# Order of the tensors in on-chip memory: where the split weights, their inputs and the ring of raw weights begin

**Profile.** How to read it: one execution, slowest core, us unless ns; L and a number is a source line. 1 busy time by engine, 2 the same in 40 slices (tenths; PEclk the granted TensorE clock), 3 DMA queues, 4 the chain that set the end, 5 groups by cost and what they waited for, 6 DMA issues and landing times.

```text
span 1764.0 us, 24804 instructions
## 1 busy us (share of the span) xinstructions
PE 1738.5 (99%) x9330; PEld 1471.1 (83%) x9330; DVE 1362.8 (77%) x1284; ACT 1126.3 (64%) x1135; POOL 134.1 (8%) x103
## 2 busy tenths in 40 slices
PE   9999999999999999999999999999999999999998
PEld 7898888899778888888888888888888878888886
DVE  3776555655689888898898888988988888965565
ACT  4654445455477777777777777777777774545443
POOL 0000000000131000000000000000000104600000
PEclk9999999999999999999999999999999999999999
DMA  9744665563499999999999999999999985446550
GB/s 296 258 162 152 214 198 182 167 191 121 133 336 391 386 382 391 355 396 386 360 394 368 379 393 362 384 392 356 394 381 365 396 297 192 143 146 200 190 188 27
DMA packets 260212, 502.86 MB, mean 285 GB/s; under 512 B 15084, under 2 KB 101669, under 8 KB 259774
## 3 DMA queue, kind: packets, MB, share of 16 engines
q1 hardware_dynamic: 252160, 474.67, 75.3%
q0 software_dynamic: 7072, 26.69, 4.8%
q10 hardware_dynamic: 926, 0.76, 0.1%
HBM read 494.18 MB, written 12.65 MB: 287 GB/s over the span
## 4 chain that ended last, share of the span: by engine, by line
PE 89%; DVE 6%; DMA 2%; ACT 1%; issue 1%; POOL 1%; SPq 0%; POOLq 0%; DVEq 0%; ACTq 0%
PE psum L638 23%; PE psum L641 23%; PE psum L640 23%; PE psum L944 8%; PE psum L946 4%; DVE psum L2558 2%; PE psum L1284 1%; DMA ring<-in_w_in 1%; PE psum L829 1%; DVE wl L1933 1%; PE psum L797 1%; ACT wh L1432 1%; PE psum L780 1%; PE psum L768 1%; PE psum L769 1%
## 5 line engine op out<-in xcount | busy, mean ns | idle before, releaser
L1933 DVE TENSOR_TENSOR wl<-ring,wh 128x2048 fp32r<-128x2048 f32 x441 | 1009.2, 2291 | 175.8 <-ACT wh L1432 174.3
L1432 ACT ACTIVATE wh<-ring 128x2048 fp32r<-128x2048 f32 x450 | 862.4, 1917 | 213.4 <-PE psum L638 164.8
L638 PE MATMUL psum<-wh,xT 128*128 128x512 f32 (+1 forms) x1104 | 420.6, 381 | 1.5 <-DVE wl L1933 1.3
L641 PE MATMUL psum<-wh,xT 128*128 128x512 f32 (+1 forms) x1104 | 413.7, 375 | 0.0
L640 PE MATMUL psum<-wl,xT 128*128 128x512 f32 (+1 forms) x1104 | 413.5, 375 | 0.0
L638 PE MATMUL psum<-wh,wnh 128*128 128x512 f32 x672 | 265.5, 395 | 0.1
L640 PE MATMUL psum<-wl,wnh 128*128 128x512 f32 x672 | 262.5, 391 | 0.0
L641 PE MATMUL psum<-wh,wnl 128*128 128x512 f32 x672 | 262.5, 391 | 0.0
L638 PEld LDWEIGHTS psum<-wh,xT 128*128 128x128 f32 x1104 | 207.8, 188 | 40.6 <-issue 2.9
L641 PEld LDWEIGHTS psum<-wh,xT 128*128 128x128 f32 x1104 | 207.8, 188 | 38.6
L640 PEld LDWEIGHTS psum<-wl,xT 128*128 128x128 f32 x1104 | 208.1, 188 | 35.8
(11 more groups left out here) (361 smaller groups left out, 1478.2 us busy)
## 6 DMA issues: line engine op xcount, KB each, us to landing
ring<-in_w_moe SPq DMA_DIRECT2D x336, 1024.0 KB, 6.6
ring<-in_w_dense SPq DMA_DIRECT2D x33, 1024.0 KB, 5.4
ring<-in_w_in_ab SPq DMA_DIRECT2D x14, 1024.0 KB, 11.2
ring<-in_w_in_cd SPq DMA_DIRECT2D x12, 1024.0 KB, 5.4
ring<-in_w_gate SPq DMA_DIRECT2D x11, 1024.0 KB, 5.4
ring<-in_w_up SPq DMA_DIRECT2D x11, 1024.0 KB, 5.6
ring<-in_w_down SPq DMA_DIRECT2D x11, 1024.0 KB, 4.9
ring<-in_w_in SPq DMA_DIRECT2D x6, 1024.0 KB, 8.1
```

The source lines that it names most:

```text
L638: last = pe.matmul(o, a[0], b_[0], start=first, stop=False)
L641: return pe.matmul(o, a[1], b_[0], start=False, stop=final)
L1432: act.activation(upper_half[i], ring[:, u_, :], ACT.Copy).then_inc(hi_ready[s_], 1)
L1933: dve.tensor_tensor(lower_half[i], ring[:, u_, :], upper_half[i].bitcast(F32), ALU.subtract)\
```

**Timings so far.**

- time, median of 3 runs: 1765.91 us (1765.25 to 1768.67)
- span of the profiled execution: 1764.0 us
- TensorE busy: 1738.5 us (99%)
- VectorE busy: 1362.8 us (77%)
- ScalarE busy: 1126.3 us (64%)
- chain of waits that ends last: PE 89%, DVE 6%, DMA 2%
- stretch 1100 to 1400 us (experts): TensorE busy 300.00 us, VectorE 267.39, ScalarE 225.20; granted TensorE clock 1.00; DMA share 1.03, 380 GB/s
- weight units: splits by ScalarE / by VectorE: 450 of 1.917 us / 441 of 2.291 us
- expert units of 1 MB / dense ones: 336 / 66
- the load queue's waits from 500 to 1400 us: 736.2 us, 317 times, all for VectorE's lower half (a ring slot coming free)

**Computes.**

```python
# layer 0: two mixers, then a dense SwiGLU;  layer 1: two mixers, then experts
y = x @ w_in                                   # 1024 x 3672 (layer 0), 1024 x 3080 (layer 1)
x = _layernorm(ALPHA * x + mix, ...)
ffn = (jax.nn.silu(x @ w1) * (x @ w3)) @ w2    # dense: 2816 wide
for e in range(8):                             # experts: 3584 wide, top 2 of 8 for each token
    y = y + _swiglu(x, w1[e], w3[e], w2[e]) * combine[..., e:e + 1]
# layer 2: attention and a convolution, then a dense SwiGLU of 2816
h = h + (jax.nn.silu(u @ w_gate) * (u @ w_up)) @ w_down
```

**Patch.** The allocations that matter change their order. No instruction, size or semaphore changes. An allocation begins at the next multiple of 32 bytes. By the sizes and this order, the tensors begin at these bytes modulo 512 in each partition:

| tensor | before | after |
|---|---|---|
| xT (inputs' halves) | 128 | 0 |
| wh[0], wl[0] | 128, 128 | 0, 0 |
| wh[1], wl[1] | 128, 128 | 128, 128 |
| wh3, wl3 | 320, 256 | 256, 256 |
| wnh, wnl | 128, 384 | 128, 256 |
| ring, x, u, y | 128 | 0 |

```diff
+        wnh = sb("wnh", [P, KT * NARROW], F32R)
+        rel = sb("rel", [33, 2, H])
+        ngc = sb("ngc", [P, 2, 8])
+        xT_both = sb("xT", [P, 2, KT, T], F32R)
+        xTh, xTl = xT_both[:, 0], xT_both[:, 1]
+        wh0 = sb("wh0", [P, UW], F32R)
+        wl0 = sb("wl0", [P, UW], F32R)
+        wi = sb("wi", [P, TT, 8])
+        topi = sb("topi", [P, 16], U32)
+        wh1 = sb("wh1", [P, UW], F32R)
+        wl1 = sb("wl1", [P, UW], F32R)
+        entry = sb("entry", [P, 4, 3], I32)
+        fold = sb("fold", [16, 8])
+        rstd_t = sb("rstd", [P, 8])
+        third_at = nc.sbuf_base
+        pr = sb("pr", [P, 2, 512])
+        pT = sb("pT", [P, 2, 512])
+        wh3 = nc.alloc_sbuf_tensor_at("wh3", [P, UW], F32R, offset=third_at)
+        third_low_at = nc.sbuf_base
+        tq = sb("tq", [P, 4, T])
+        nr = sb("nr", [P, TT, 512])
+        wl3 = nc.alloc_sbuf_tensor_at("wl3", [P, UW], F32R, offset=third_low_at)
+        wnl = sb("wnl", [P, KT * NARROW], F32R)
         ring = sb("ring", [P, UNITS, UW])
         x = sb("x", [P, TT, D])
         u = sb("u", [P, TT, D])
-        wh = sb("wh", [P, 2, UW], F32R)
-        wl = sb("wl", [P, 2, UW], F32R)
-        xT_both = sb("xT", [P, 2, KT, T], F32R)
-        xTh, xTl = xT_both[:, 0], xT_both[:, 1]
-        wnh = sb("wnh", [P, KT * NARROW], F32R)
-        wnl = sb("wnl", [P, KT * NARROW], F32R)
         lnw = sb("lnw", [P, 2, D])
...
-        upper_half = [wh[:, 0, :], wh[:, 1, :], wh3[:, :]]
-        lower_half = [wl[:, 0, :], wl[:, 1, :], wl3[:, :]]
+        upper_half = [wh0[:, :], wh1[:, :], wh3[:, :]]
+        lower_half = [wl0[:, :], wl1[:, :], wl3[:, :]]
```

More of the change, by code:

```diff
@@ L162, in build @@
         ones = sb("ones", [P, P])
-        rel = sb("rel", [33, 2, H])
         bias = sb("bias", [P, H, T])
@@ L166, in build @@
         gnorm = sb("gnorm", [P, P])
-        fold = sb("fold", [16, 8])
+        half = sb("half", [P, 8])
         cw = sb("cw", [P, 4, 32])
[L169 to L172, removed]
         tk = sb("tk", [P, 4, T])
@@ L181, in build @@
         kiT = sb("kiT", [P, T])
-        wi = sb("wi", [P, TT, 8])
         score_at = nc.sbuf_base
@@ L186, in build @@
         lg = sb("lg", [P, 2, 512])
[L187 to L190, removed]
         gnat = sb("gnat", [P, TT, T])
         gT = sb("gT", [P, 2, T])
-        ngc = sb("ngc", [P, 2, 8])
         ga_at = nc.sbuf_base
@@ L197, in build @@
         small = sb("small", [P, 256])
-        rstd_t = sb("rstd", [P, 8])
-        topi = sb("topi", [P, 16], U32)
         trip_i = sb("trip_i", [1, 1], I32)
-        half = sb("half", [P, 8])
         cur = sb("cur", [P, 4])
         row_at = sb("row_at", [P, 4], I32)
-        entry = sb("entry", [P, 4, 3], I32)
         entry_at = sb("entry_at", [P, 1], I32)
```

**Effect.** Run time went up by 0.58%.

The changed kernel takes 1776.25 us (median of 4 runs, 1775.38 to 1777.36) against 1766.16 us for the kernel before, measured beside it: a ratio of 1.0058, 95% interval 1.0044 to 1.0073. The profiled execution has a span of 1773.5 us against 1764.0 us, so 9.5 us more. The instructions are the same 24,804 in the same order, two lines further down in the file (L638 before is L640 after).

A forecast was written before the change was run, and what follows sets the result against it. TensorE, busy 99%, was taken to bound the kernel almost everywhere. Gains of 5.6 us (expert units) and 2.2 us (dense units) give 7.8, less a little for waits at stage edges: 1765.9 - 7.4 = 1758.5 us, range 1753.5 to 1768.

The forecast's parts named there:

- What bounds the kernel, and where the change acts: Almost everywhere: TensorE bounds, busy 99%; the change acts only through the rate at which matmuls follow each other.
- which property of the address makes a unit slow: Experts' stage: the third pair, slow at 320 and 256, becomes fast at 256; 112 units at 0.05 us, 5.6 us less.
- The other side: Pairs with another remainder than the input halves are slow, two of three after: 1773.7 us; chance of over 0.2% slower 0.16.
- The dense up projections: Third pair's units there become as fast as the others: 22 of 66 dense units at about 0.10 us, 2.2 us less.
- The other engines would take nothing back: Experts' stage: VectorE (267 us of 300) has room, the load queue mostly waits for free slots; neither takes the gain back.

**Why the prediction was wrong.**

**What bounds the kernel, and where the change acts: right.** The prediction said that TensorE bounds the kernel and that the change can act only through the distance between the starts of its matmuls. TensorE is busy without a gap in the experts' stage in both kernels, and this stage went from 952.99 to 963.49 us, against 9.5 us of the whole span (1764.0 to 1773.5).

**The step that failed: which property of the address makes a unit slow.** The prediction saw that with three pairs of weight halves in turn one unit in three was slower (231 ns a matmul against 227 in the experts' stage), rightly gave it there to the third pair, whose halves began at 320 and 256 modulo 512 while the others began at 128, and concluded that the third pair would be fast at 256 and nothing else would change, 5.6 us less in that stage. It took the remainder as a property of the weight half alone. What counts is how the weight half lies against the input half that the same matmuls read. In the experts' stage a matmul follows the last after 226.7 ns where the two begin at the same remainder modulo 256, and after 231 to 235 ns in the mean where they are 64 or 128 bytes apart. In the kernel before, the inputs' halves, the hidden halves and two weight pairs all agreed modulo 256, and only the 112 units of the third pair did not. In the changed kernel the inputs are at 0 and the pairs at 0, 128 and 256, so the second pair doesn't agree (64 up units); and the hidden halves, at 128 and 256, disagree with each other, so that all 112 down units are slow. The third pair gained in its up units (2.1 us less, settling at 227 ns instead of 231), and its down units became slower still (235 ns, 1.6 us more).

**The main cause, shown.** The change puts operands of the same matmuls 128 bytes apart modulo 256, and TensorE's matmuls then follow each other more slowly. With the second weight pair alone moved from 128 to 0, where the inputs are, the experts' stage lost 6.6 of the 10.5 us (956.89 us), and the kernel took 1772.41 us. With only the upper hidden half moved modulo 256 (from 128 to 0), that stage lost 6.2 us (957.25), and the kernel took 1769.55 us. With all of them at 0 (the lower hidden half at 256) it lost 15.5 us, which also does away with the third pair's slow units of the kernel before, and the kernel took 1760.19 us, 0.9966 of the kernel before. The other way round, moving nothing but the inputs' halves by 128 bytes modulo 256 in the kernel before cost 12.1 us in that stage and gave 1775.71 us, nearly the time of the whole change. With the ring alone put back, nothing was regained (1778.03 us).

**The other side, named but priced too low in chance.** The sentence on how the time could end on the other side, that a pair is slow when it has another remainder than the inputs, was the right mechanism in the experts' stage, and its time, 1773.7 us, was 2.6 us short. That it came so near is partly luck. It counted two slow pairs of three, the second and the third; but 256 bytes away is as good as equal there, and in the up projections only the second was slow. It left out the down projections, whose two hidden halves the change pulls apart (from 128 and 384 to 128 and 256), so that there all three were slow. The two errors partly offset each other. The table of remainders shows that pull. The step could have been taken from it: before, every fast unit of the experts' stage had both operands at the same remainder modulo 256, so "fast at 128" and "fast when equal" fitted the rows equally well, and the change tells them apart.

**The dense up projections: wrong sign.** The prediction gave the slow unit there (5.65 us for 16 pairs of matmuls, against 5.55) to the third pair as well and counted 2.2 us of gain for 22 dense units. By the order of the units in the code, the slow one was the second pair's, at the same remainder as its inputs, and the third pair's was the fast one. In the changed kernel the third pair's units of the first dense layer took 5.65 us, and that layer became 1.9 us longer, in part by its down units (5.60 us against 5.49); the last dense layer changed by 0.1. Moving the third pair to the common remainder in the kernel before made its dense units 5.65 us too, and the two dense layers 2.0 us longer together, while the experts' stage became 4.5 us shorter. That took 1.9 us off the span, and the time was 1764.40 us, which can't be told from the one before.

**The other engines would take nothing back: right.** The splits of the weights kept their 2.29 and 1.92 us, and the load queue's wait for free slots changed by 2 us in a stretch of 900. In the kernel with all operands at 0, which did gain 5.0 us in the experts' stage, nothing took it back there either.

The Trainium skill, "TensorE: Matmul & The Clock Gate", section "Step-by-step: what each phase is for", says that TensorE has two independent read ports and that loading the next weights doesn't steal read bandwidth from the running matmul. No run here times the two reads one by one, but for this stream that sentence lacks a condition: the same loads and matmuls, at a granted clock of 1.00, ran at 227 or at 233 ns a matmul by nothing but where the two operands begin. The same page, section "Back-to-back issue gap", gives about 216 ns for 512 columns as the gap of a matmul by itself, and about 131 ns for a stream of weight loads and matmuls; the fastest units here, in fp32r with a load for each matmul, took 226.7 ns, near the first figure and far from the second.

Open: what in the memory makes the 256 bytes, and why the dense up projections behave otherwise. They have the roles of the operands exchanged and a moving operand of two pieces, and neither was tried alone. Of the third pair's old place (64 and 0 modulo 256 with inputs at 128) one thing is known: with the inputs moved to 0, so that only its upper half was 64 bytes away, its up units were slow too, at 233 ns; what 128 bytes in the lower half alone cost wasn't tried. The first mixer's 1.7 us between the two profiled executions is a stretch at the lower clock level in the kernel before that the changed kernel's execution didn't have; the kernel with the ring alone put back had it again (0.50 from 16 to 18 us) and a first mixer as long as before. Why VectorE's `u` came 1.2 us earlier in the last mixer isn't known.

**What to carry to other kernels.**

Where matmuls run back to back with a weight load each, read the distance between their starts unit by unit: a cycle in it with the period of the buffers in rotation can come from where these buffers lie. In a stream like the experts' one here, give the moving and the stationary operand the same remainder modulo 256, both halves of a split input too, and judge a shift of one tensor by all the matmuls that read it together with another. Here this was worth 5 to 15 us of about 950, from the order of the allocations alone; a stage with other roles of the operands has to be looked at by itself, since it may want the opposite.

**What the runs showed that was not expected.**

- A slow unit delays the next one. Behind a slow up unit, three matmuls of a well placed unit took 232, 232 and 231 ns before they were back at 227; behind a slow down unit of the changed kernel it was nine (238, 234, 236, 224, 231, 235, 229, 232, 231). This made up most of the 2.5 us that the first pair's up units lost in the changed kernel; with the second pair put right it was 0.2.
- The distances repeat within a nanosecond or so and have rhythms: 227 throughout; 234, 224, 237, 229, 237, 229; 233, 232, 235 in threes; and in the dense up projections 232, 118, 241, 120, 236, 113 (353 ns for a pair of matmuls, where the fast dense units have 347).
- The rhythm depends on history too. In the last dense layer the first pair begins at the same remainder as xT both in the changed kernel and in the one with every operand at 0, and takes 5.56 us a unit in one and 5.64 in the other. They differ in the down unit ahead of it, of the second pair, at 128 in one and at 0 in the other. In the kernel with only the upper hidden half moved, the same units of this layer, with the same operands, took 5.55 us in some rounds of the loop and 5.65 in others. Starts of the first pair's unit and of the third pair's, changed kernel:

```profile
1709.35 0.40 PE L946 MATMUL psum<-xT,wh 128*128 128x512 f32 x1
...
1714.91 0.39 PE L946 MATMUL psum<-xT,wh 128*128 128x512 f32 x1
```

and the kernel with every operand at 0:

```profile
1695.44 0.39 PE L946 MATMUL psum<-xT,wh 128*128 128x512 f32 x1
...
1701.08 0.40 PE L946 MATMUL psum<-xT,wh 128*128 128x512 f32 x1
```
